# Feed-forward input of a two-layer decoder in float32: seven block products in place of eight

## The chip, the cores and the metric

One core of one Trainium2 chip runs the whole program as one launch. The metric is the device time in microseconds (us), median of several runs. Engines are named TensorE (PE in the rows; PEld is its loading of weights), VectorE (DVE), ScalarE (ACT), GpSimd (POOL) and SyncE (SP). SBUF is the on-chip memory of 128 partitions, PSUM the memory into which TensorE accumulates.

## What is computed

Two decoder layers, for a prompt of 512 tokens and eight single tokens ("samples") with the same weights. Each layer is a mixer (attention and mLSTM heads, or a gated recurrence) and a feed-forward part, each followed by a layer norm. The change touches the feed-forward part alone:

```
u = x*(1+scale(c)) + shift(c)
gate, up = split(u @ w_ffn_in[li], 2)          w_ffn_in[li]: 1024 x 5632
y = (silu(gate) * up) @ w_ffn_out[li]          w_ffn_out[li]: 2816 x 1024
x = LayerNorm(ALPHA*x + (1+gate(c))*y)
```

All arithmetic is float32 in its result. TensorE multiplies a shortened float32 (fp32r), so each operand is split into a high part and a low part (operand less high part), and each product is three matmuls: high x high, high x low, low x high.

## The kernel before

**Layout.** Features lie on the partitions. 512 prompt tokens and 8 samples are two halves (`hf` in tensors such as `UH[:, k, hf]`) of 260 columns. The input of a feed-forward part is `UH` (high) and `UL` (low): 8 tiles of 128 features (`k`) by 2 halves by 260.

**Stages.** A layer's feed-forward runs as four stages: `fi{l}0`, `fo{l}0`, `fi{l}1`, `fo{l}1`, for the two halves of the 2816 hidden features. An `fi` stage has 11 chunks. A chunk is 512 KB of `w_ffn_in`: 8 `k` tiles by 128 gate columns and 128 up columns, [128 partitions, 2048]. So there are 44 such chunks. A chunk yields two PSUM groups, gate and up, each [128, 2, 260]; PSUM has four group buffers (`NGRP`).

**One chunk.** SyncE loads it into one of four `raw` buffers. ScalarE's `hi` copies it to `whi` (high part), VectorE's `lo` makes `wlo = raw - whi`, both 2048 elements wide at once; `whi` and `wlo` have two buffers. TensorE's `products` does 8 `k` x 2 groups x 3 x 2 halves = 96 matmuls of 128x128 by 128x260 (L2764). Then ScalarE makes `silb = silu(gate)` from PSUM (L1326), VectorE `hb = up * silb` (L2258) and a copy of one element (L2261), ScalarE the high part `HH` (L1336), VectorE the low part `HL` (L2266). `HH` and `HL` feed the `fo` stage.

**What sets the order.** Nothing is scheduled at run time: each engine runs its instructions in the order in which the code writes them, and semaphores tie the engines (`wait_ge`, `then_inc`). `settled` makes an engine wait for its own last operation. Per chunk `c` VectorE's list is: product, tiny copy, low part of chunk `c+2`, low part of `h`. ScalarE's: SiLU, high part of chunk `c+2`, in the first `fi` stage of a layer the scaling of one residual tile (`keep`, L1260), high part of `h`.

**The start of a layer's feed-forward.** The first two chunks of `fi{l}0` are split ahead into buffers of their own and are multiplied one token half at a time (`first_two_by_halves`, matmuls in L2773), while the layer norm before still makes the second half: per tile `t` GpSimd centers (L862), VectorE makes `gn` (L2204), ScalarE the high part `UH` (L1246), VectorE the low part `UL` (L2211). When these are done GpSimd's `ln_keep` multiplies the eight residual tiles by `rstd` (L874, 520 elements each), one after the other.

## Time and profile before

| | |
|---|---|
| median of 3 runs | 1520.35 us (1518.74 to 1520.53) |
| span of the profiled execution | 1520.7 us (no other time of its own is given) |
| TensorE busy, matmuls | 1411.2 us (93%), 12244 |
| VectorE busy | 789.2 us (52%) |
| ScalarE busy | 533.7 us (35%) |
| GpSimd busy | 324.1 us (21%) |
| mean granted clock of TensorE | 0.965 |
| bytes moved by DMA | 175.06 MB, mean 115 GB/s |

The span runs from the first to the last instruction. A busy share is an average over stages with different limits; matmuls are pipelined and overlap in the records, so the distance between two of them is shorter than the duration of one. The granted clock is 1.00 at 2.4 GHz and 0.50 at 1.2 GHz. A row of a view names the line of the kernel, the engine, the operation, what is written from what, and its shape.

### The profile page before, as it was taken

To read this page: it belongs to the slowest core of one execution; us is meant where nothing else is said; L and a number is where in the kernel's file an instruction comes from. 1 tells how busy PE (TensorE), PEld (TensorE's weight loads), DVE (VectorE), ACT (ScalarE), POOL (GpSimd) and SP (SyncE) were. 2 spreads that over 40 slices of the span, in tenths; PEclk is the share of its full clock that TensorE was granted. 3 is DMA by queue.
4 is the path that set the end of the run, shared out by engine and by line. 5 is a ranking of instruction groups with operands and counts; after the bars stand their busy time and mean duration, and the time that the engine had idled before them with its cause. 6 is when DMAs were issued, how large, how long until landed. Compare 5 with 4: busy or idle time off the path is not lost.

```text
span 1520.7 us, 29446 instructions
## 1 busy us (share of the span) xinstructions
PE 1411.2 (93%) x12244; PEld 1350.3 (89%) x12244; DVE 789.2 (52%) x1183; ACT 533.7 (35%) x760; POOL 324.1 (21%) x303
## 2 busy tenths in 40 slices
PE   4999987889898999999999999997989999999996
PEld 4899976656697999999999889997979999999995
DVE  4533258764657532333324788897674333333346
ACT  1311152334432432113223446883443321232224
POOL 2000031122054300000003537363641000000054
PEclk8899998889998999999999999998999999999999
DMA  9632287668630332343322312222603224432211
GB/s 312 216 110 57 84 282 247 228 230 290 214 106 7 84 84 67 91 135 84 85 66 87 110 42 80 88 70 55 184 1 111 76 66 122 111 84 76 67 39 57
DMA packets 213503, 175.06 MB, mean 115 GB/s; under 512 B 9079, under 2 KB 183932, under 8 KB 213252
## 3 DMA queue, kind: packets, MB, share of 16 engines
q1 hardware_dynamic: 208448, 160.13, 34.3%
q0 software_dynamic: 4800, 13.23, 2.6%
q8 instruction: 81, 1.33, 0.4%
q14 instruction: 34, 0.28, 0.1%
q10 hardware_dynamic: 140, 0.09, 0.0%
HBM read 167.87 MB, written 5.63 MB: 114 GB/s over the span
## 4 chain that ended last, share of the span: by engine, by line
PE 53%; DVE 12%; ACT 3%; issue 1%; POOL 0%; DVEq 0%; ACTq 0%; POOLq 0%
PE ps L2764 44%; PE ps L2793 4%; PE ps L2773 4%; DVE gn L2204 2%; DVE wlo L1990 2%; DVE UL L2211 1%; DVE xc L2322 1%; DVE rstd L2177 1%; ACT whi L1179 1%; DVE xc L2357 1%; DVE xc L2356 1%; DVE qT L2342 0%; DVE tv L2169 0%; ACT xT L1253 0%; DVE xT L2154 0%
## 5 line engine op out<-in xcount | busy, mean ns | idle before, releaser
L2764 PE MATMUL ps<-UH,whi 128*128 128x260 f32 x1840 | 371.8, 283 | 9.4 <-DVE wlo L1990 9.4
L2764 PE MATMUL ps<-UH,wlo 128*128 128x260 f32 x1840 | 371.2, 283 | 0.0
L2764 PE MATMUL ps<-UL,whi 128*128 128x260 f32 x1840 | 370.7, 283 | 0.0
L1179 ACT ACTIVATE whi<-raw 128x2048 fp32r<-128x2048 f32 (+3 forms) x104 | 178.0, 1712 | 441.0 <-PE ps L2764 388.6
L2764 PEld LDWEIGHTS ps<-UH,whi 128*128 128x128 f32 x1840 | 284.3, 189 | 11.2 <-DVE wlo L1990 8.5
L2764 PEld LDWEIGHTS ps<-UH,wlo 128*128 128x128 f32 x1840 | 284.2, 189 | 0.0
L2764 PEld LDWEIGHTS ps<-UL,whi 128*128 128x128 f32 x1840 | 283.4, 189 | 0.0
L1990 DVE TENSOR_TENSOR wlo<-raw,whi 128x2048 fp32r<-128x2048 f32 (+3 forms) x104 | 224.9, 2162 | 80.8 <-ACT whi L1179 79.0
L2258 DVE TENSOR_TENSOR hb<-ps,silb 128x520 f32<-128x520 f32 x44 | 30.8, 699 | 268.0 <-PE ps L2764 247.9
L830 POOL COPY accS<-xT 128x520 f32<-128x520 f32 x4 | 2.5, 621 | 622.2 <-DVE xT L2136 622.2
L2764 PE MATMUL ps<-HH,whi 128*128 128x260 f32 x484 | 97.4, 283 | 0.0
L2764 PE MATMUL ps<-HH,wlo 128*128 128x260 f32 x484 | 97.2, 282 | 0.0
L2764 PE MATMUL ps<-HL,whi 128*128 128x260 f32 x484 | 97.1, 282 | 0.0
L2133 DVE TENSOR_TENSOR stmp<-ps,modT 128x8 f32<-128x8 f32 x36 | 6.0, 166 | 133.2 <-PE ps L2764 116.8
L2764 PEld LDWEIGHTS ps<-HH,whi 128*128 128x128 f32 x484 | 74.6, 189 | 0.0
L2764 PEld LDWEIGHTS ps<-HL,whi 128*128 128x128 f32 x484 | 74.5, 188 | 0.0
L2764 PEld LDWEIGHTS ps<-HH,wlo 128*128 128x128 f32 x484 | 74.3, 188 | 0.0
L1326 ACT ACTIVATE silb<-ps 128x520 f32<-128x520 f32 x44 | 26.7, 606 | 127.1 <-PE ps L2764 109.3
L727 POOL DMA_DIRECT2D page<-in_cache_k x16 | 8.8, 548 | 231.2 <-PE ps L2465 124.7
L862 POOL TENSOR_TENSOR xT<-xT,mu 128x256 f32<-128x256 f32 x64 | 47.4, 741 | 49.8 <-ACT mu L1227 45.4
L2938 PE MATMUL ps<-raw,cF 128*32 128x128 f32 x1536 | 49.2, 283 | 6.3 <-DVE ctmp L1649 2.9
L2938 PEld LDWEIGHTS ps<-raw,cF 128*32 128x32 f32 x1536 | 42.3, 114 | 13.2 <-DVE ctmp L1649 3.7
(510 smaller groups left out, 2586.2 us busy)
## 6 DMA issues: line engine op xcount, KB each, us to landing
raw<-in_w_ada SPq DMA_DIRECT2D x96, 512.0 KB, 6.7
raw<-in_w_ffn_in SPq DMA_DIRECT2D x88, 512.0 KB, 5.1
raw<-in_w_in_even SPq DMA_DIRECT2D x24, 512.0 KB, 4.8
raw<-in_w_ffn_out SPq DMA_DIRECT2D x32, 384.0 KB, 4.0
raw<-in_w_ffn_out SPq DMA_DIRECT2D x32, 320.0 KB, 3.4
...
```

The source lines that it names most:

```text
L862: pool.tensor_tensor(x, x, mu[:, hf, 0:HALF], ALU.subtract).then_inc(d_ready, 1)
L1179: ins = nc.scalar.activation(whi[w % 2][:, 0:f], raw[c % NRAW][:, 0:f], ACT.Identity)
L1326: ins = nc.scalar.activation(silb[c % 2][:], pT(g), ACT.Silu)
L1990: ins = v.tensor_tensor(wl_[:, 0:f], raw[c % NRAW][:, 0:f], wh[:, 0:f].bitcast(F32), ALU.subtract)
L2177: v.reciprocal(rstd[:, hf], tv[:, hf]).then_inc(rstd_ready, 1)
L2204: v.scalar_tensor_tensor(gn[:, t], xT[:, t, hf, 0:HALF], gain, rstd[:, hf, 0:HALF], ALU.mult, ALU.mult).then_inc(n_ready, 1)
L2211: v.scalar_tensor_tensor(UL[:, t, hf, 0:HALF], gn[:, t], B9[:, r + 1, t, 0:1], UH[:, t, hf, 0:HALF].bitcast(F32), ALU.add, ALU.subtract).t ...
L2258: v.tensor_tensor(hb[c % 2][:], pT(g), silb[c % 2][:], ALU.mult).then_inc(h_ready, 1)
L2764: ins = T.matmul(ps(g)[:, hf, 0:HT], wt(k, m), x[:, k, hf], start=(k == 0 and wt is wh and x is xh), stop=(k == s.k - 1 and wt is wl_))
L2773: ins = T.matmul(ps(g)[:, hf, 0:HT], wt(k, m), xt[:, k, hf], start=(k == 0 and wt is wh and xt is xh), stop=(k == s.k - 1 and wt is wl_), ...
L2793: ins = T.matmul(ps(g)[:, hf, 0:HT], w(k, m), x[:, k, hf], start=(i == 0 and w is wh and x is xh), stop=(i == s.k - 1 and w is wl_))
L2938: ins = T.matmul(ps(g)[32 * j:32 * j + 32, 0, 0:P], cF[:, 4 * e + k], raw[gc % NRAW][:, w0:w0 + P], start=(e == 0 and k == 0), stop=(e == ...
```

## The change

Every chunk of the `fi` stages except the first two of `fi00` and `fi10` (40 of 44) is taken as a product of 2 x 2 blocks: the weights by `k` half (`a11`, `a12` for gate, `a21`, `a22` for up) and the tokens by `k` half and token half. Seven products of 4 `k` tiles are made in place of eight (Winograd's form of Strassen's scheme), from four sums of weight blocks and four sums of token blocks, and running sums of the products give the four output blocks.

- **Products.** `seven_products` on TensorE: product `b` is 4 `k` x 3 = 12 matmuls of the same shape, 84 in a chunk. Products 0, 2, 4 and 6 accumulate in the first half of the up group's PSUM buffer, 1 and 3 in its second half, 5 in the gate group's. Between them intermediate sums are taken out: products 2, 3 and 4 wait for ScalarE's `copy_product` (j = 0, 1, 2), product 6 for VectorE's `add22`.
- **Weight splits.** High and low parts are made per block of 512 (`hi7`, `lo7`). The seven blocks of one chunk fill both `whi` buffers, so the next chunk's block `b` can only be written after this chunk's product `b`.
- **Weight sums.** Block 1 is `a21 + a22`, block 4 `a11 - a21`: GpSimd's `weight_sum`, which for the next chunk waits until the low part of block 3 is made (and, for the first chunk of `fi{l}1`, until the `fo` stage before has ended). Blocks 2 and 3 come from differences that VectorE makes in `lo7` behind the low parts 0 and 1.
- **Token sums.** Once per layer GpSimd's `token_sum` makes four sums of [128, 4, 260] (1040 elements), with high parts by ScalarE (`token_high`) and low parts by VectorE (`token_low`) between the work of the first three chunks. For this `gn` is kept for both halves.
- **After the products.** Three adds from PSUM on VectorE (`add12`, `add22`, `add11`, 260 elements), one SiLU of 520 elements in SBUF (`silu_sums`), two products of 260 and a memset (`gated_sums`).
- **Residual.** GpSimd's eight multiplications (`keep_normalized`) now follow one by one on the weight sums of chunks 3 to 10, and ScalarE's `keep` goes to chunks 3 to 10.
- SyncE frees a `raw` buffer after the seventh low part; the `fo` stages are as before, but the splits of `fi{l}1`'s first chunk stand in the last two chunks of `fo{l}0`.

```diff
+    split_seven = [st[f"fi{l}{hf}"].chunks[c] for l in range(2) for hf in range(2) for c in range(2 * (1 - hf), 11)]
+    seven_index = {c: i for i, c in enumerate(split_seven)}
+    split_chunks = [c for c in range(n_chunks) if not is_ada(c) and c not in seven_index]
...
+        def seven_source(c, b):
+            r = raw[c % NRAW][:].rearrange("p (k g m) -> p k g m", k=8, g=2)
+            a11, a12, a21, a22 = r[:, 0:4, 0], r[:, 4:8, 0], r[:, 0:4, 1], r[:, 4:8, 1]
+            return (a11, wsum[:], a11, wsum[:], a21, a12, a22)[b]
...
+            def weight_sum(n, part):
+                i = seven_index[n]
+                a11, a12, a21, a22 = (seven_source(n, b) for b in (0, 5, 4, 6))
+                if part == 0:
+                    pool.wait_ge(raw_loaded[n % NRAW], 32 * (n // NRAW + 1))
+                    if holder[n][1] not in seven_index:
+                        slot_free(pool, n, 1)
+                    if i >= 1:
+                        pool.wait_ge(seven_lo, 7 * i - 3)
+                    ins = pool.tensor_tensor(wsum[:], a21, a22, ALU.add)
+                else:
+                    ins = pool.tensor_tensor(a21, a11, a21, ALU.subtract)
+                ins.then_inc(wsum_ready, 1)
+                settled(pool, wsum_ready)
...
+                token_sum(r, 0)
+                token_sum(r, 1)
+                token_sum(r, 2)
+                token_sum(r, 3)
...
+                    for part in range(2):
+                        weight_sum(n0[3 + t], part)
                     keep_normalized(t)
+                for n in n1:
+                    for part in range(2):
+                        weight_sum(n, part)
...
+            def hi7(c, b):
+                i = seven_index[c]
+                act.wait_ge(raw_loaded[c % NRAW], 32 * (c // NRAW + 1))
+                block_free(act, c, b)
+                if b in (1, 4):
+                    act.wait_ge(wsum_ready, 2 * i + (1 if b == 1 else 2))
+                if b in (2, 3):
+                    act.wait_ge(wdiff_ready, 2 * i + b - 1)
+                nc.scalar.activation(seven_block(b)[0], seven_source(c, b), ACT.Identity).then_inc(seven_hi, 1)
+                settled(act, seven_hi)
...
+                    for c in range(first, s.n):
+                        k = k0 + c
+                        n = ch[c + 1] if c + 1 < s.n else None
+                        copy_product(s, c, k, 0)
+                        if c > 0:
+                            high_h(s, c - 1, k - 1)
+                        if n is not None:
+                            hi7(n, 0)
+                        copy_product(s, c, k, 1)
+                        if n is not None:
+                            hi7(n, 1)
+                        copy_product(s, c, k, 2)
+                        if n is not None:
+                            for b in range(2, 5):
+                                hi7(n, b)
+                        else:
+                            hi(f0)
+                        silu_sums(s, c)
+                        if n is not None:
+                            hi7(n, 5)
+                        if hf == 0 and 3 <= c < 3 + KD:
+                            keep(2 * l, c - 3)
+                        if n is not None:
+                            hi7(n, 6)
+                    high_h(s, s.n - 1, k0 + s.n - 1)
+                    hi(f0 + 1)
                     s = st[f"fo{l}{hf}"]
                     for c in range(s.n):
...
+            def lo7(c, b):
+                high, low = seven_block(b)
+                dve.wait_ge(seven_hi, 7 * seven_index[c] + b + 1)
+                v.tensor_tensor(low, seven_source(c, b), high.bitcast(F32), ALU.subtract).then_inc(seven_lo, 1)
+                settled(dve, seven_lo)
+                if b < 2:
+                    a11, a12 = seven_source(c, 0), seven_source(c, 5)
+                    dve.wait_ge(wsum_ready, 2 * seven_index[c] + 2)
+                    if b == 0:
+                        ins = v.tensor_tensor(a11, wsum[:], a11, ALU.subtract)
+                    else:
+                        ins = v.tensor_tensor(wsum[:], a12, a11, ALU.subtract)
+                    ins.then_inc(wdiff_ready, 1)
+                    settled(dve, wdiff_ready)
...
+                    for c in range(first, s.n):
+                        k = k0 + c
+                        n = ch[c + 1] if c + 1 < s.n else None
+                        if n is not None:
+                            lo7(n, 0)
+                        if c > 0:
+                            low_h(s, c - 1, k - 1)
+                        if n is not None:
+                            lo7(n, 1)
+                            lo7(n, 2)
+                        add12(s, c)
+                        add22(s, c)
+                        if n is not None:
+                            lo7(n, 3)
+                            lo7(n, 4)
+                        else:
+                            lo(f0)
+                        add11(s, c)
+                        if n is not None:
+                            lo7(n, 5)
+                        gated_sums(s, c, k)
+                        if n is not None:
+                            lo7(n, 6)
+                    low_h(s, s.n - 1, k0 + s.n - 1)
+                    lo(f0 + 1)
                     if l == 0 and hf == 1:
...
+            def gated_sums(s, c, k):
+                i = seven_index[s.chunks[c]]
+                g = s.g0 + 2 * c + 1
+                sil, h = ff_buffers(s, c)
+                dve.wait_ge(silu_ready, i + 1)
+                link(v.tensor_tensor(h[:, 1], h[:, 1], sil[:, 1], ALU.mult))
+                wait_filled(dve, g)
+                free(v.tensor_tensor(h[:, 0], ps(g)[:, 0, 0:HT], sil[:, 0], ALU.mult), g)
+                dve.wait_ge(freed[g % NGRP], g // NGRP + 1)
+                v.memset(sml[:, 5:6], 0.0).then_inc(h_ready, 1)
+                settled(dve, h_ready)
...
+                i = seven_index[s.chunks[c]]
+                def later(per):
+                    return 0 if it is None else it * per
+                ga, gb_ = s.g0 + 2 * c, s.g0 + 2 * c + 1
+                for b in range(7):
+                    if b == 0:
+                        begin(gb_, it, 1)
+                    if b == 5:
+                        begin(ga, it, 1)
+                    if b in (2, 3, 4):
+                        pe.wait_ge(copied, 3 * i + b - 1 + later(6))
+                    if b == 6:
+                        pe.wait_ge(u3_used, i + 1 + later(2))
+                    pe.wait_ge(seven_lo, 7 * i + b + 1 + later(14))
+                    if tokens_new is not None and b in (1, 6):
+                        pe.wait_ge(t_lo, 10 * tokens_new + (1 if b == 1 else 10))
+                    out = ps(ga)[:, 0, 0:HT] if b == 5 else ps(gb_)[:, int(b in (1, 3)), 0:HT]
+                    wh, wl_ = seven_block(b)
+                    for k in range(4):
+                        if tokens_new is not None and b in (2, 4):
+                            pe.wait_ge(t_lo, 10 * tokens_new + 2 * b - 3 + k + 1)
+                        xh, xl = token_block(b, k)
+                        for wt, x in ((wh, xh), (wh, xl), (wl_, xh)):
+                            ins = T.matmul(out, wt[:, k], x, start=(b in (0, 1, 5) and k == 0 and wt is wh and x is xh),
+                                           stop=(k == 3 and wt is wl_), skip_group_check=True)
+                    if b < 5:
+                        ins.then_inc(product_filled, 1)
+                    else:
+                        done(ins)
...
```

**In the order of VectorE** (before, two of the equal chunks of `fi00`). `hb` is the product with SiLU, `HL` the low part of `h`:

```order
L2258 TENSOR_TENSOR hb_141<-ps,silb_139 128x520 [waits psum_freed3,psum_filled,hlo_ready]
L2261 COPY sml<-ps 1x1 [waits h_ready]
L1990 TENSOR_TENSOR wlo<-raw,whi 128x2048 [waits hi_done,psum_freed0]
L2266 TENSOR_TENSOR HL<-hb_141,HH 128x520 [waits hhi_ready,lo_done]
L2258 TENSOR_TENSOR hb_140<-ps,silb_138 128x520 [waits psum_freed1,psum_filled,hlo_ready]
```

In these five rows stand one whole chunk and the start of the next: four operations per chunk.

**In the order of VectorE** (with the change, one chunk of `fi00` from the memset that ends the chunk before to `add22`, and a part of what follows; L2247 is a low part of a weight block, L2253 and L2255 are the weight differences, L2554 `add12`, L2562 `add22`):

```order
L2585 MEMSET sml 128x1 [waits psum_freed2]
L2247 TENSOR_TENSOR wlo<-raw,whi 128x512 [waits seven_hi,h_ready]
L2247 TENSOR_TENSOR wlo<-raw,whi 128x512 [waits seven_hi,seven_lo]
L2253 TENSOR_TENSOR raw<-wsum,raw 128x4x128 [waits weight_sums_ready,seven_lo]
L2530 TENSOR_TENSOR HL<-hb_141,HH 128x520 [waits hhi_ready,weight_differences_ready]
L2247 TENSOR_TENSOR wlo<-wsum,whi 128x512 [waits seven_hi,hlo_ready]
L2255 TENSOR_TENSOR wsum<-raw 128x512 [waits weight_sums_ready,seven_lo]
L2247 TENSOR_TENSOR wlo<-raw,whi 128x512 [waits seven_hi,weight_differences_ready]
L2554 TENSOR_TENSOR silb_140<-ps,silb_140 128x260 [waits product_copied,product_filled,seven_lo]
L2562 TENSOR_TENSOR hb_142<-ps,hb_142 128x260 [waits product_filled,pre_ready]
L2247 TENSOR_TENSOR wlo<-wsum,whi 128x512 [waits seven_hi,u3_used]
```

The low parts of the next chunk's blocks are now spread over the chunk, each behind its own high part (`seven_hi`). The rest of the chunk is:

```order
L2247 TENSOR_TENSOR wlo<-raw,whi 128x512 [waits seven_hi,seven_lo]
L2570 TENSOR_TENSOR silb_140<-ps,silb_140 128x260 [waits psum_filled,seven_lo]
L2572 COPY sml<-ps 1x1 [waits pre_ready]
L2247 TENSOR_TENSOR wlo<-raw,whi 128x512 [waits seven_hi,psum_freed3]
L2581 TENSOR_TENSOR hb_142<-hb_142,silb_140 128x260 [waits silu_of_sums,seven_lo]
L2583 TENSOR_TENSOR hb_142<-ps,silb_140 128x260 [waits psum_filled,dve_step]
L2585 MEMSET sml 128x1 [waits psum_freed0]
```

L2570 is `add11`, L2581 and L2583 are the two products of `gated_sums`. The low part of block 5 stands between `add11` and these.

**In the order of ScalarE** (with the change, one chunk of `fi00` from the first copy of a product; L1329 is a high part of a weight block, L1513 `copy_product`, L1480 `high_h`, L1521 `silu_sums`, L1409 `keep`):

```order
L1513 ACTIVATE silb_140<-ps 128x260 [waits h_ready,token_sums,product_filled,seven_hi]
L1480 ACTIVATE HH<-hb_141 128x520 [waits h_ready,product_copied]
L1329 ACTIVATE whi<-raw 128x512 [waits product_filled,raw_loaded3,hhi_ready]
L1513 ACTIVATE hb_142<-ps 128x260 [waits hlo_ready,product_filled,seven_hi]
L1329 ACTIVATE whi<-wsum 128x512 [waits product_filled,weight_sums_ready,raw_loaded3,product_copied]
L1513 ACTIVATE silb_140<-ps 128x260 [waits product_filled,seven_hi]
L1329 ACTIVATE whi<-raw 128x512 [waits product_filled,weight_differences_ready,raw_loaded3,product_copied]
L1329 ACTIVATE whi<-wsum 128x512 [waits product_filled,weight_differences_ready,raw_loaded3,seven_hi]
L1329 ACTIVATE whi<-raw 128x512 [waits product_filled,weight_sums_ready,raw_loaded3,seven_hi]
L1521 ACTIVATE silb_140<-silb_140 128x520 [waits pre_ready,seven_hi]
L1329 ACTIVATE whi<-raw 128x512 [waits psum_filled,raw_loaded3,silu_of_sums]
L1409 ACTIVATE xT<-xT,lnA 128x520 [waits normalized_kept,seven_hi]
```

Row 2 (`high_h`) waits for the memset of VectorE's rows above and stands ahead of block 0's high part; `silu_sums` waits for `add11` (`pre_ready`) and stands ahead of block 5's.

## Rows read from the trace of the kernel before

**Rows 1.** The page: busy time, share of the span and instructions of each engine.

```profile
PE 1411.2 (93%) x12244; PEld 1350.3 (89%) x12244; DVE 789.2 (52%) x1183; ACT 533.7 (35%) x760; POOL 324.1 (21%) x303
```

**Rows 2.** The chain that ended last, from 495 us on: start, us, what.

```profile
505.09 104.04 PE ps L2764 x864
609.13 7.93 PE ps L2793 x66
...
672.32 11.50 PE ps L2793 x96
683.82 115.33 PE ps L2764 x960
799.15 7.93 PE ps L2793 x66
```

**Rows 3.** Windows: length, busy PE, PEld, DVE, ACT, POOL; PEclk, DMA share, GB/s.

```profile
505.00:609.00 104.00, 103.91 (x865) 103.91 (x866) 36.56 (x37) 32.69 (x35) 7.65 (x4) 1.00 0.31 86
```

**Rows 4.** Groups of VectorE by shape: count, busy us, mean ns, idle before.

```profile
L2342 DVE TENSOR_TENSOR qT<-qT,xc 128x520 f32<-128x520 f32 x10 | 7.0, 701 | 1.6 <-ACT qT L1418 1.2
...
L2261 DVE COPY sml<-ps 1x1 f32<-1x1 f32 x44 | 6.5, 147 | 4.5
...
L1920 DVE TENSOR_TENSOR ML<-mxb,MH 128x512 fp32r<-128x512 f32 x8 | 5.5, 692 | 0.3
...
L2167 DVE TENSOR_TENSOR tv<-ps,tv 128x260 f32<-128x260 f32 x8 | 3.4, 428 | 22.4 <-ACT tv L1229 22.4
...
L2298 DVE MEMSET sml<- 128x1 f32 x12 | 0.7, 59 | 2.0 <-DVE proj L2295 2.0
```

**Rows 5.** Groups of ScalarE by shape.

```profile
L1336 ACT ACTIVATE HH<-hb 128x520 fp32r<-128x520 f32 x44 | 28.2, 641 | 27.3 <-DVE hb L2258 26.1
...
L1260 ACT ACTIVATE xT<-xT,lnA 128x520 f32<-128x520 f32 x24 | 19.8, 824 | 0.8
...
L1179 ACT ACTIVATE whi<-raw 128x1024 fp32r<-128x1024 f32 x5 | 5.3, 1061 | 0.2
...
L1140 ACT ACTIVATE MH<-mxb 128x512 fp32r<-128x512 f32 x8 | 5.1, 632 | 7.8 <-DVE mxb L1914 7.8
...
L1227 ACT ACTIVATE mu<-ps 128x260 f32<-128x260 f32 x8 | 3.1, 388 | 17.0 <-PE ps L2867 17.0
```

**Rows 6.** Groups of GpSimd by shape.

```profile
L862 POOL TENSOR_TENSOR xT<-xT,mu 128x256 f32<-128x256 f32 x64 | 47.4, 741 | 49.8 <-ACT mu L1227 45.4
...
L765 POOL TENSOR_TENSOR cmd<-cm,cn 128x512 f32<-128x512 f32 x4 | 5.1, 1270 | 58.6 <-ACT cm L981 58.6
```

**Rows 7.** VectorE in order of time: start, duration, what, [idle <-releaser].

```profile
496.65 0.48 DVE L2211 SCALAR_TENSOR_TENSOR UL<-gn,B,UH 128x256 fp32r<-128x256 f32 x1 [0.18 <-ACT UH L1246]
...
501.90 3.06 DVE L1990 TENSOR_TENSOR wlo<-raw,whi 128x2048 fp32r<-128x2048 f32 x1 [0.97 <-ACT whi L1179]
504.99 1.68 DVE L2266 TENSOR_TENSOR HL<-hb,HH 128x520 fp32r<-128x520 f32 x1
506.71 0.70 DVE L2258 TENSOR_TENSOR hb<-ps,silb 128x520 f32<-128x520 f32 x1
507.51 0.15 DVE L2261 COPY sml<-ps 1x1 f32<-1x1 f32 x1
507.70 2.30 DVE L1990 TENSOR_TENSOR wlo<-raw,whi 128x2048 fp32r<-128x2048 f32 x1
```

**Rows 8.** ScalarE in order of time, at the same place.

```profile
496.04 0.51 ACT L1246 ACTIVATE UH<-gn,B 128x256 fp32r<-128x256 f32 x1 [0.54 <-DVE gn L2204]
```

**Rows 9.** GpSimd in order of time in the same stretch.

```profile
497.31 8.81 POOL L874 TENSOR_TENSOR xT<-xT,rstd 128x520 f32<-128x520 f32 x5 [8.64 <-DVE UL L2211]
...
502.89 3.23 POOL L874 TENSOR_TENSOR xT<-xT,rstd 128x520 f32<-128x520 f32 x1
```

**Rows 10.** Busy time by engine in two short stretches in which TensorE pauses.

```profile
476.00:479.00 3.00, 2.59 (x12) 2.59 (x13) 2.79 (x7) 1.46 (x3) 0.00 (x0) 0.50 0.01 3
1002.00:1008.00 6.00, 4.70 (x40) 4.49 (x38) 5.89 (x4) 5.81 (x9) 5.76 (x4) 1.00 0.01 3
```

349 lines of the change are left out of this document (291 added, 58 removed).

## The prediction

> **What bounds the kernel now.** I began with the page's busy line: TensorE is busy for 93% of the span, VectorE for half of it [rows 1]. A share is an average, so I went to the chain of waits for the stages that change. There each of the four feed-forward input stages is one unbroken piece of matmuls [rows 2]: from 683.82 us, 960 matmuls take 115.33 us, 0.1201 us each, so a chunk of 96 takes 11.53 us. The windows agree: from 505 to 609 us TensorE idles 0.09 us, at full granted clock (2.4 GHz), and VectorE works 36.56 us of 104 [rows 3]. These stages are bound by TensorE, and a matmul less saves 0.12 us as long as everything else keeps up. A changed chunk has 84 matmuls in 7 products of 1.441 us: 10.09 us. In 40 chunks 57.7 us could go. What must be read is whether the other engines keep up with 10.09 us.
>
> **What VectorE does per chunk.** Before: one low part of 2048 elements, a product of 520, a tiny copy, a low part of 520. After, by the order shown above: 7 low parts and 2 weight differences of 512, a low part of 520, three sums of 260 that read PSUM, two products of 260, the tiny copy and a memset. From [rows 4]: 9 x 0.692 + 0.70 + 5 x 0.428 + 0.147 + 0.059 = 9.27 us. Between two operations lie 0.03 us, after one that reads PSUM 0.10 us (504.96 to 504.99, 507.41 to 507.51 in [rows 7]): 17 gaps, about 0.8 us. So VectorE alone needs 10.07 us, as long as TensorE. Cutting one operation into seven costs it six times the fixed part of 0.16 us (0.692 us for 512 against 2.30 us for 2048).
>
> **What ScalarE adds.** Its own sum fits: 7 high parts of 0.63, three copies of 0.39, a SiLU and a high part of 0.64, and in the first stage 0.82 for the kept residual, under 8.6 us [rows 5]. But each engine works its list strictly in order, and two places of the lists make a ring. (a) ScalarE makes the high part of the next chunk's block 0 behind `high_h` of the chunk before, which waits for VectorE's memset; VectorE meanwhile has one low part (0.72) where ScalarE needs 0.10 + 0.64 + 0.03 + 0.63 + 0.10 = 1.50 us: VectorE idles 0.8 us. (b) The high part of block 5 stands behind `silu_sums`, which waits for VectorE's `add11`; behind `add11` VectorE has only the copy: 0.10 + 0.64 + 0.04 + 0.63 + 0.10 = 1.5 us, idle 1.2 us. The hand-over of 0.10 us is from ScalarE's end at 496.55 to VectorE's start at 496.65 [rows 7, 8]. One turn of the ring is 10.07 + 0.8 + 1.2, about **12.0 us**, without TensorE in it. TensorE isn't part of it: products 2, 3 and 4 wait for ScalarE's copies and product 6 for `add22`, together under 2.5 us of pauses in 12, none above 1 us.
>
> **What GpSimd adds.** GpSimd's operation with two inputs takes 0.741 us at 256 and 1.270 us at 512 elements [rows 6], so 2.4 us at 1040. While it runs, a VectorE operation with both inputs in SBUF is held: the low part at 504.99 took 1.68 us for 0.70, that at 501.90 took 3.06 us for 2.30; and GpSimd's own took 3.23 us at 502.89 for 1.3 [rows 7, 9]. The product at 506.71, with one input in PSUM, took its 0.70 us. They exclude each other for about 1.0 us per GpSimd operation of 520 (its time less 0.3). For the change: the two weight sums of a chunk start behind the low part of block 3. The first falls under `add11`, the copy and the idle time of (b). The second holds block 5's low part for about 0.43 us: **12.45 us**. In the first stage of a layer a third GpSimd operation, the residual's, comes right behind and holds the product with SiLU for 0.95 us: **13.4 us** in the six chunks where it meets the full ring. The bounds of a hold are 0 and 1.0 us each; 0.43 and 0.95 are what the order gives. The Trainium skill (SBUF — State Buffer, "Who interferes with whom") has the loser blocked for the winner's whole instruction; by that each exposed hold would be up to 0.27 us longer and the sum about 7 us higher.
>
> **The sum**, per layer. First stage (chunks 2 to 10), counted from the end of the last token low part (497.13 us, [rows 7]):
> - Weight sums of chunk 2 and the first token sum now run on GpSimd while VectorE makes the second half's tokens, the path that sets the start: holds of 1.0 + 1.0 + 2.1, so 4.0 us later (0 to 4.1).
> - From there to chunk 2's memset VectorE has some 38 operations: 13 low parts and 4 differences at 0.72, four parts of the token sums of 1040 and 520 elements (2 x 1.27, 2 x 0.73), 8 of 260 at 0.52, two gated products with copies 1.96, sums, products, copy and memset 2.8: 25.2 us. Holds by two token sums and five smaller operations: 8.2. Idle at SiLU's table load: 1.2. Together 34.6 us.
> - Chunks 3 to 8: 6 x 13.4 = 80.4. Chunk 9, no sums running: 12.0. Then TensorE ends the stage 7.1 us later (product 3 at 1.3, four products).
> Sum 4.0 + 34.6 + 80.4 + 12.0 + 7.1 = 138.1 us, against 609.13 - 497.13 = 112.0 [rows 2, 7]: +26.1.
>
> Second stage: GpSimd's first weight sum waits until the stage before has ended, so block 1 is late by 3 us, and VectorE's list up to chunk 0's memset comes to 22 us from the stage's start. Then 8 x 12.45 + 12.0 + 7.1: 140.7 us, against 799.15 - 672.32 = 126.8 [rows 2]: +13.9.
>
> Both layers: 2 x 40.0 = +80 us. DMA moves the same bytes; its share is 0.31 [rows 3], and a raw buffer is freed a chunk's fraction later with four of them in rotation: nothing. The output stages keep their order: nothing. The span is 1520.7 us and the median of the runs 1520.35, so what lies around the span is below what I can tell: 1520.7 + 80 = **1600 us**, slower by 5.3%.
>
> **The rivals.**
> 1. *The holds cost nothing* (GpSimd always falls into the ring's idle time). For: the idle times are as long as two holds. Against: the order puts the second sum at block 5. Chunks of 12.0, starts 4 + 6 us shorter: about +16 per layer, 1553 us.
> 2. *TensorE stays the bound* (other side: faster). Mechanism: the ring is shorter than 10.09 us, because hand-overs overlap or short operations cost VectorE less than 0.69. It decides once the ring falls by 1.9 us in all stages. Then the starts still cost: in the first stage 4.0 + 26.7 (TensorE's end of chunk 2, by VectorE's list up to `add22`, plus product 6) + 8 x 10.09 = 111.4 against 112.0, nothing; the second stage gains 11 x 1.44 less a start of 5.3: 10.5. Two layers: -22, 1499 us; with the starts hidden too, 1463. Against: every duration in the ring has its own row, and VectorE's 10.07 us leave no room.
> 3. *The granted clock falls.* A stretch with long waits on VectorE ran at half clock (1.2 GHz; 0.50 from 476 us), one with 4.7 busy in 6 us did not (1.00) [rows 10]. At half clock a product takes 2.88 us and a chunk 20.2 us: if one chunk in five ran so, 8 x 7.5 = 60 us more, 1660. The Trainium skill (TensorE: Matmul & The Clock Gate, "HAM oscillation") warns of just such pauses repeated each pass. The pauses here are under 1 us, like those of the stretch at 1.00.
>
> **How the numbers follow.** Forecast (ring with holds; 1553 with none, 1616 if the second sum always holds a full 1.0 us, 1625 with 2 us more in each start) 0.68; rival 1, or a ring somewhat shorter still (1525 to 1553), 0.14; rival 2 0.12; rival 3 0.06. The range, 1535 to 1625, leaves out rivals 2 and 3 and the part of rival 1 that would be no change: 2 in 10. Within 0.2% (3 us, what a measurement of this kernel can tell) only a ring of about 11.5 us with short starts would come: 0.03, taken from rival 1's share. Faster 0.12, same 0.03, slower 0.85.
>
> **What would show it.** In the profile after: 480 matmuls fewer at 0.12 us each; TensorE with pauses of 2 to 3 us per chunk in these stages, put down to the sum before product 6 and to the copies; the product with SiLU once per 12.4 us (second stage) and 13.4 us (first); low parts of 0.69 us, some of 1.1 to 1.7; VectorE busy over 80% there; waits of VectorE for ScalarE at blocks 0 and 5. I am wrong if TensorE runs these stages without pauses, or if the chunk takes under 11.5 us: then (a) or (b) was not a wait. If the chunk is right but the total isn't, the starts were mis-sized.

## The result, and the profile after

The changed kernel takes 1605.32 us in the median (1603.03 to 1606.37, four runs), beside 1520.32 us for the kernel before on the same chip. The ratio is 1.0559, with a 95% interval of 1.0544 to 1.0574: slower by 85 us. The forecast was 1600 us with a range of 1535 to 1625. The span of the profiled execution is 1603.4 us and the mean granted clock 0.947, against 1520.7 us and 0.965.

The busy line of the page of the changed kernel, engine by engine, to be set beside [rows 1]:

```profile
PE 1393.8 (87%) x11764; PEld 1315.3 (82%) x11764; DVE 1064.8 (66%) x1723; ACT 694.4 (43%) x1140; POOL 460.7 (29%) x397
```

TensorE has 480 matmuls fewer and is still busy for 87% of a longer span; VectorE has 540 instructions more and 276 us more to do. VectorE's share of 66% doesn't point to it as the bound; the chain of waits does. These are its pieces from the end of the first stage of layer 0 on (start, us, what):

```profile
625.39 7.45 PE ps L3306 x60
632.84 7.89 PE ps L3177 x66
640.73 55.27 PE ps L3148 x462
696.22 1.30 POOL wsum L955
697.59 1.28 POOL raw L957
...
1307.09 7.44 PE ps L3306 x60
1314.53 7.89 PE ps L3177 x66
...
1510.91 6.00 PE ps L3306 x48
```

In the stages of the change the long pieces of matmuls of [rows 2], 104.04 and 115.33 us, are gone; only the last 48 or 60 matmuls of a stage (L3306) are one piece, and ahead of them the chain steps through VectorE and ScalarE. The output stages are as they were: 462 matmuls in 55.27 us, 55.25 before.

Here is one turn of the ring, from one chunk's end to the next, in the first stage. The rows are VectorE's of the changed kernel in order of time (start, us, what, [idle before <-releaser]); L2247 are the low parts, L2253 and L2255 the weight differences, L2554, L2562 and L2570 the three sums from PSUM, L2581 and L2583 the gated products, L2585 the memset that ends a chunk:

```profile
559.98 0.06 DVE L2585 MEMSET sml<- 128x1 f32 x1
560.08 0.69 DVE L2247 TENSOR_TENSOR wlo<-raw,whi 128x512 fp32r<-128x512 f32 x1
561.54 0.69 DVE L2247 TENSOR_TENSOR wlo<-raw,whi 128x512 fp32r<-128x512 f32 x1 [0.77 <-ACT whi L1329]
562.27 0.69 DVE L2253 TENSOR_TENSOR raw<-wsum,raw 128x512 f32<-128x512 f32 x1
...
566.84 0.69 DVE L2247 TENSOR_TENSOR wlo<-wsum,whi 128x512 fp32r<-128x512 f32 x1
567.56 0.69 DVE L2247 TENSOR_TENSOR wlo<-raw,whi 128x512 fp32r<-128x512 f32 x1
568.29 0.43 DVE L2570 TENSOR_TENSOR silb<-ps,silb 128x260 f32<-128x260 f32 x1
568.75 0.15 DVE L2572 COPY sml<-ps 1x1 f32<-1x1 f32 x1
570.22 1.11 DVE L2247 TENSOR_TENSOR wlo<-raw,whi 128x512 fp32r<-128x512 f32 x1 [1.32 <-ACT whi L1329]
571.36 1.40 DVE L2581 TENSOR_TENSOR hb<-hb,silb 128x260 f32<-128x260 f32 x1
572.80 0.43 DVE L2583 TENSOR_TENSOR hb<-ps,silb 128x260 f32<-128x260 f32 x1
573.29 0.06 DVE L2585 MEMSET sml<- 128x1 f32 x1
```

ScalarE at (b) of the same turn, and GpSimd's three operations of that chunk:

```profile
568.81 0.64 ACT L1521 ACTIVATE silb<-silb 128x520 f32<-128x520 f32 x1 [2.25 <-DVE silb L2570]
569.48 0.63 ACT L1329 ACTIVATE whi<-raw 128x512 fp32r<-128x512 f32 x1
```

```profile
567.70 1.72 POOL L955 TENSOR_TENSOR wsum<-raw 128x512 f32<-128x512 f32 x1 [8.53 <-DVE wlo L2247]
569.49 1.29 POOL L957 TENSOR_TENSOR raw<-raw 128x512 f32<-128x512 f32 x1
570.86 1.62 POOL L1012 TENSOR_TENSOR xT<-xT,rstd 128x520 f32<-128x520 f32 x1
```

The memsets are 13.31 us apart (559.98 to 573.29); this distance is called the period below. It is made of 9.8 us of work and small gaps, 0.77 us idle for the high part of block 0, 1.32 us idle for that of block 5, and two operations that GpSimd holds: the low part of block 5 takes 1.11 us in place of 0.69, the product with SiLU 1.40 in place of 0.43. Each of the two begins while a GpSimd operation runs (569.49 + 1.29 = 570.78; 570.86 + 1.62 = 572.48). In the second stages there is no third GpSimd operation and the period is 12.33 us (742.06 to 754.39). In two turns there VectorE starts the low part of block 5 late: 1.69 us idle ahead of 0.74 us at 752.67, though ScalarE's high part had ended at 752.19, and 1.67 us ahead of 0.76 at 802.26. The turn is no longer for it, since what is lost ahead of the low part is spared in its hold. It isn't the hold itself that shows as a wait: e3 below, whose weight sums read nothing, has the same 1.69 and 1.67 us in the same two chunks (733.55 and 781.86), and there the turns take 12.28 and 12.27 us in place of about 11.93. What delays VectorE in these two chunks stays open.

Busy time by engine in four of its chunks and in five of the second stage (columns as in [rows 3]):

```profile
559.98:613.20 53.22, 43.39 (x338) 40.97 (x338) 42.67 (x68) 30.76 (x52) 18.49 (x12) 1.00 0.23 67
742.06:804.01 61.95, 53.28 (x422) 51.20 (x422) 47.77 (x85) 34.35 (x60) 15.03 (x10) 1.00 0.29 80
```

VectorE is at work for 80% of the first stretch and 77% of the second, where over 80% was forecast. Most of the missing fifth is the two idle times of the ring (2.09 of 13.31 us); the rest is mainly the small gaps between operations. TensorE idles 10 us in 53, at full clock throughout, with pauses of up to 1.4 us where the forecast had none above 1.

### The profile page after: what moved, and what is told of

The parts are those of the page before. It is cut to its first block, busy times and chain, and to the rows that moved or that the text cites. A ratio compares the mean times of both kernels' runs of the same rounds, so it can differ in the third digit from the quotient of the medians.

```text
span 1603.4 us, 30605 instructions
## 1 busy us (share of the span) xinstructions
PE 1393.8 (87%) x11764; PEld 1315.3 (82%) x11764; DVE 1064.8 (66%) x1723; ACT 694.4 (43%) x1140; POOL 460.7 (29%) x397
## 4 chain that ended last, share of the span: by engine, by line
DVE 34%; PE 25%; ACT 10%; issue 3%; POOL 1%; ACTq 0%; DVEq 0%; POOLq 0%
PE ps L3148 14%; DVE wlo L2247 11%; ACT whi L1329 4%; PE ps L3157 4%; PE ps L3177 3%; PE ps L3306 2%; DVE gn L2469 2%; DVE wsum L2255 2%; DVE hb L2581 2%; DVE raw L2253 2%; ACT silb L1521 1%; ACT HH L1480 1%; DVE wlo L2239 1%; DVE xc L2706 1%; DVE UL L2476 1%
## 5 line engine op out<-in xcount | busy, mean ns | idle before, releaser
L3306 PE MATMUL ps<-UH,whi 128*128 128x260 f32 x640 | 189.6, 296 | 59.7 <-ACT hb L1513 46.1
L1316 ACT ACTIVATE whi<-raw 128x1408 fp32r<-128x1408 f32 (+3 forms) x64 | 101.3, 1583 | 242.1 <-PE ps L3148 188.1
L2247 DVE TENSOR_TENSOR wlo<-raw,whi 128x512 fp32r<-128x512 f32 x200 | 155.0, 775 | 74.4 <-ACT whi L1329 69.9
L3306 PE MATMUL ps<-UL,whi 128*128 128x260 f32 x640 | 183.4, 287 | 0.0
L3306 PEld LDWEIGHTS ps<-UH,whi 128*128 128x128 f32 x640 | 123.5, 193 | 72.9 <-issue 65.3
L3306 PE MATMUL ps<-UH,wlo 128*128 128x260 f32 x640 | 183.1, 286 | 0.0
L3306 PE MATMUL ps<-tH,whi 128*128 128x260 f32 x480 | 144.3, 301 | 42.9 <-ACT silb L1513 13.9
L2239 DVE TENSOR_TENSOR wlo<-raw,whi 128x1408 fp32r<-128x1408 f32 (+3 forms) x64 | 131.5, 2054 | 39.1 <-ACT whi L1316 38.4
L1329 ACT ACTIVATE whi<-raw 128x512 fp32r<-128x512 f32 x200 | 126.4, 632 | 42.4 <-DVE raw L2253 16.6
L3306 PE MATMUL ps<-tL,whi 128*128 128x260 f32 x480 | 140.3, 292 | 0.0
L3306 PE MATMUL ps<-tH,wlo 128*128 128x260 f32 x480 | 140.2, 292 | 0.0
L3306 PEld LDWEIGHTS ps<-tH,whi 128*128 128x128 f32 x480 | 94.8, 198 | 48.7 <-issue 31.3
L3306 PEld LDWEIGHTS ps<-UH,wlo 128*128 128x128 f32 x640 | 123.3, 193 | 0.0
L3306 PEld LDWEIGHTS ps<-UL,whi 128*128 128x128 f32 x640 | 123.2, 192 | 0.0
```

What stands on the lines that cost most here:

```text
L1316: ins = nc.scalar.activation(whi[w][:, 0:f], raw[c % NRAW][:, 0:f], ACT.Identity)
L1329: nc.scalar.activation(seven_block(b)[0], seven_source(c, b), ACT.Identity).then_inc(seven_hi, 1)
L2239: ins = v.tensor_tensor(wl_[:, 0:f], raw[c % NRAW][:, 0:f], wh[:, 0:f].bitcast(F32), ALU.subtract)
L2247: v.tensor_tensor(low, seven_source(c, b), high.bitcast(F32), ALU.subtract).then_inc(seven_lo, 1)
L3306: ins = T.matmul(out, wt[:, k], x, start=(b in (0, 1, 5) and k == 0 and wt is wh and x is xh), stop=(k == 3 and wt is wl_), skip_group_che ...
```

## The experiments

The number behind each time is its ratio to the kernel before, with its 95% interval. The kernel before was measured anew beside each set of runs, with medians from 1519.24 to 1520.05 us. Periods are read from the traces.

**1. e1_block5_first** (the changed kernel, one line of ScalarE's list moved)

```diff
                             for b in range(2, 5):
                                 hi7(n, b)
+                            hi7(n, 5)
...
                         silu_sums(s, c)
-                        if n is not None:
-                            hi7(n, 5)
```

> The changed kernel, but ScalarE makes the high part of the next chunk's block 5 ahead of silu_sums instead of behind it; nothing else moves. Ring theory: VectorE no longer waits for ScalarE behind add11, but then meets both holds of GpSimd, so a chunk of the second stage goes from 12.34 to about 12.0 us and one of the first from 13.31 to about 12.0; 2 x (6 x 1.3 + 8 x 0.3) = 20 us less, about 1584 us. Rival (TensorE with its waits for ScalarE's copies is the bound, as the page's largest group of TensorE idle time says): the copies come no earlier, so no change, 1605 us or more.

Measured: 1578.89 us (ratio to the kernel before 1.0397, 1.038 to 1.0415), 26 us less than the changed kernel, with periods of 11.95 and 11.94 us. VectorE at the place of (b):

```profile
564.81 0.15 DVE L2571 COPY sml<-ps 1x1 f32<-1x1 f32 x1
564.99 1.02 DVE L2246 TENSOR_TENSOR wlo<-raw,whi 128x512 fp32r<-128x512 f32 x1
566.05 1.41 DVE L2580 TENSOR_TENSOR hb<-hb,silb 128x260 f32<-128x260 f32 x1
```

The 1.32 us of idle time are gone, and behind the copy comes the low part at once. So (b) was a wait between two lists, as the prediction read it. But the low part now takes 1.02 us: it begins inside GpSimd's first sum (1.70 us from 563.76 on), which had fallen into the idle time. The idle time had hidden a hold.

**2. e2_blocks5_0_first** (on top of it, (a) taken away as well)

```diff
                         copy_product(s, c, k, 0)
-                        if c > 0:
-                            high_h(s, c - 1, k - 1)
                         if n is not None:
                             hi7(n, 0)
+                        if c > 0:
+                            high_h(s, c - 1, k - 1)
```

> As e1_block5_first, and ScalarE also makes the high part of block 0 ahead of high_h of the chunk before. Ring theory: the second idle time of VectorE (0.77 us per chunk) goes too: chunks of about 11.2 us in the second stage and 11.5 in the first, bound by VectorE's own 10 us and the holds; about 1562 us. It stays above the kernel before, because VectorE's list with holds is no shorter than TensorE's 11.53 us was and the starts remain. Rival (TensorE and copies): no change from e1.

Measured: 1556.0 us (1.0249, 1.0229 to 1.0268), periods 11.61 and 11.21 us. VectorE has hardly a wait left in the repeated chunks of these stages (0.30 and 0.28 us in two of them) and is still slower than TensorE's 10.09 us. Two moved lines have given back 49 of the 85 us.

**3. e3_no_weight_sum_reads** (the changed kernel, GpSimd's weight sums left out: memsets, which read nothing, stand in their place)

```diff
-                    ins = pool.tensor_tensor(wsum[:], a21, a22, ALU.add)
+                    ins = pool.memset(wsum[:], 0.0)
                 else:
-                    ins = pool.tensor_tensor(a21, a11, a21, ALU.subtract)
+                    ins = pool.memset(a21, 0.0)
```

> The changed kernel with GpSimd's two weight sums per chunk replaced by memsets of the same places (the sums of weight blocks 1 and 4 are left out, so the products are of other numbers); order and waits unchanged. Hold theory: without SBUF inputs they hold nobody, chunks of 12.0 us in both stages, and the holds in the starts (weight sums of chunks 2, 3, 4, about 5 us a layer) and the wait for the sums at the start of the second stage (about 3 us) go: 1605 - 2 x (6 x 1.3 + 8 x 0.35 + 8) = about 1568 us. Rival (GpSimd only costs where VectorE waits anyway): 1600 us or more.

Measured: 1565.46 us (1.0306, 1.0284 to 1.0327), periods 11.95 and about 11.93 us. In the same place as above:

```profile
560.12 0.69 DVE L2247 TENSOR_TENSOR wlo<-raw,whi 128x512 fp32r<-128x512 f32 x1 [1.32 <-ACT whi L1329]
560.85 0.43 DVE L2581 TENSOR_TENSOR hb<-hb,silb 128x260 f32<-128x260 f32 x1
```

The idle time stays at 1.32 us and the holds vanish: the low part takes 0.69 us and the product 0.43. The ring and the holds are two separate costs. The residual's operation, which does read, now runs at 558.78 for 1.30 us, inside the idle time, and meets neither; ScalarE's rewrite of the residual is still in its place, so it isn't what made the first stage's period the longer one. The memsets are also shorter than the sums, and at this place they are over before the low part begins; that they hold nobody is seen elsewhere in the chunk. Two engines at work at once don't exclude each other by that alone: a memset of 0.53 us ran at 569.53 in the middle of the low part of 0.69 us at 569.41, and neither grew. The 11.95 us are the bare ring, for which the prediction had 12.0.

**4. e4_two_of_three_matmuls** (the changed kernel with a third of its matmuls left out in these stages)

```diff
-                        for wt, x in ((wh, xh), (wh, xl), (wl_, xh)):
+                        for wt, x in ((wh, xh), (wl_, xh)):
```

> The changed kernel with the matmuls high weights x low tokens left out of the seven products (56 matmuls per chunk instead of 84, 6.7 us of TensorE time instead of 10.1); order and waits unchanged. Ring theory: the chunks stay at 12.3 and 13.3 us, only the last four products of a stage and a little of the starts get shorter: 1590 to 1600 us. Rival (TensorE is still the bound, with pauses added): up to 40 x 28 x 0.12 = 134 us less, and at least half of that.

Measured: 1598.16 us (1.0521, 1.0496 to 1.0546). With 1120 matmuls fewer, the kernel gains 7 us. The same stretch as in the windows above:

```profile
560.00:613.20 53.20, 38.59 (x227) 36.88 (x225) 42.66 (x69) 30.70 (x52) 18.41 (x12) 0.74 0.24 67
```

227 matmuls stand in place of 338, and the granted clock has gone down to 0.74, so a part of the stretch ran at 1.2 GHz, and the period is 13.27 us as before. Because of the lower clock TensorE's busy time fell by less than its matmuls, from 43.39 to 38.59 us. Still, had TensorE set the period, these 4.8 us would have shortened it, and it hasn't moved by more than 0.04 us. Together with e1 and e2, which leave TensorE its work and shorten the period by up to 1.7 us, this shows that TensorE isn't the bound of these stages.

**5. e5_blocks56_together** (on e2: the high and the low part of blocks 5 and 6, which lie side by side, made in one operation of 1024 elements each)

```diff
+                if b == 6:
+                    nc.scalar.activation(last_blocks_of(0), last_source(c), ACT.Identity).then_inc(seven_hi, 2)
+                    settled(act, seven_hi, 2)
+                    return
...
-                        if n is not None:
-                            lo7(n, 5)
                         gated_sums(s, c, k)
```

> On top of e2_blocks5_0_first: the high parts of blocks 5 and 6 of a chunk are one operation of 1024 elements, the low parts too, both at the place of block 6 (behind silu_sums on ScalarE, behind the memset on VectorE). Ring theory: VectorE loses one operation (0.2 us) and the low part that stood behind add11; GpSimd's first sum then falls wholly under add11, the copy and the wait for SiLU. Chunks of about 10.8 us in the second stage, 11.4 in the first, about 1535 us. Rival (by now TensorE with its waits is the bound, since 10.1 us of products and pauses are nearly as long): less than 8 us under e2.

Measured: 1564.16 us (1.0304, 1.0278 to 1.033), periods 11.80 and 11.47 us. The expectation was wrong, in sign too: 8 us slower than e2. VectorE around (b), then GpSimd:

```profile
705.46 0.15 DVE L2585 COPY sml<-ps 1x1 f32<-1x1 f32 x1
706.26 1.52 DVE L2594 TENSOR_TENSOR hb<-hb,silb 128x260 f32<-128x260 f32 x1 [0.65 <-ACT silb L1533]
```

```profile
704.41 1.71 POOL L963 TENSOR_TENSOR wsum<-raw 128x512 f32<-128x512 f32 x1 [6.63 <-DVE wlo L2260]
706.20 1.29 POOL L965 TENSOR_TENSOR raw<-raw 128x512 f32<-128x512 f32 x1
```

The merged operation does take 1.23 us in place of twice 0.69. But with block 5 gone, nothing stands between the copy and the product with SiLU: VectorE idles 0.65 us, and then the product meets GpSimd's second sum, which began 0.06 us ahead of it, and takes 1.52 in place of 0.43 us.

**6. e6_two_sum_buffers** (on e5: the first sum has two buffers and is started by the second weight difference, earlier in the chunk; the second sum is started by the low part of block 3, as before; and the sums of the second stage's first chunk no longer wait for the end of the output stage)

```diff
+                    if chunk_stage[n].name[3] == "1" and n == chunk_stage[n].c0:
+                        wait_filled(pool, chunk_last_use(n - 5))
...
                     if i >= 1:
-                        pool.wait_ge(seven_lo, 7 * i - 3)
-                    ins = pool.tensor_tensor(wsum[:], a21, a22, ALU.add)
+                        pool.wait_ge(wdiff_ready, 2 * i)
+                    ins = pool.tensor_tensor(wsum_of(n)[:], a21, a22, ALU.add)
                 else:
+                    if i >= 1:
+                        pool.wait_ge(seven_lo, 7 * i - 3)
```

> On top of e5_blocks56_together: the weight sum of blocks 1 and 3 has two buffers, so that GpSimd's first sum of the next chunk starts behind VectorE's second difference and runs under the two adds that read PSUM, and only the second starts behind the low part of block 3; the sums of the second stage's first chunk are made in the stage before. Hold theory: hardly a hold is left in the second stage, chunks of about 10.4 us there and 10.8 in the first, and the second stage starts 3 us earlier: about 1515 us, level with the kernel before. Rival (the place of a GpSimd operation doesn't matter, only its length): no change from e5.

Measured: 1529.9 us (1.007, 1.0044 to 1.0096), periods 11.53 and 10.49 us. 34 us less for no instruction less, and by two causes of about the same size. The first is the holds: the first sum now lies mostly under the sums from PSUM, and the second under a low part that had begun ahead of it, the last sum, the copy and the wait for SiLU; the shorter chunks are worth about 10 us a layer. The second is the earlier sums of the second stage's first chunk: from the last memset of the first stage to the first one of the second it is 73.19 us in place of 82.09 in layer 0, and 73.48 in place of 81.99 in layer 1, where 3 us a layer were expected. The total is 15 us short of the expectation all the same. The first stage's period, 0.73 us above the 10.8 expected in twelve chunks, accounts for 9 of them, and the rest isn't accounted for. In the first stage the third GpSimd operation came to lie on the product with SiLU, 1.54 us for 0.43.

**7. e7_earlier_starts** (on e6: the sums of each layer's chunk 2 moved ahead, one of them into the layer norm, with memory of their own)

```diff
                 half_sums(r, 1)
+                if r in (0, 2):
...
+                    weight_sum(st[f"fi{r // 2}0"].chunks[2], 0)
                 ln_center(r, 1)
```

> On top of e6_two_sum_buffers: chunk 2 of a layer's first stage has a sum buffer of its own, outside the buffer that layer 1's chunk 1 still uses; its first weight sum is made before the second token half is centered, its second sum and the first token sum only after all of gn. Theory: layer 1's start, which waits for the end of chunk 1 before the first sum, gets some 9 us shorter, layer 0's some 2 us: about 1503 us, faster than the kernel before by about 1%. Rival (the starts are VectorE's list and not this wait): under 3 us less than e6.

Measured: 1522.87 us (1.0029, 1.0009 to 1.0049), 7 us less than e6 and 20 us over the expectation. The traces show what moved: layer 1's start is shorter by 10 us, as the theory had it (chunk 2's memset 367.73 us after the last one of layer 0 in place of 377.77), and layer 0's isn't (530.30 in place of 529.83). The periods are as in e6, 11.52 us in the first stage. So 15 of the 20 us were missing in e6 already.

**8. e8_residual_moved** (on e7: the residual's operations moved out of the first stage)

```diff
                         weight_sum(n0[3 + t], part)
-                    keep_normalized(t)
+                wait_filled(pool, chunk_last_use(n0[-1]))
+                for t in range(KD):
+                    keep_normalized(t)
...
-                        if hf == 0 and 3 <= c < 3 + KD:
-                            keep(2 * l, c - 3)
...
                     for c in range(s.n):
+                        if hf == 0:
+                            keep(2 * l, c)
```

> Edit, on top of e7_earlier_starts: the residual's eight third operations on GpSimd and ScalarE's eight rewrites of the residual leave the chunks 3 to 10 of the first stage and run beside the output stage behind it, where TensorE's 462 matmuls (55.3 us) cover them; the residual's additions then wait tile by tile. In e7's trace the first stage has a period of 11.52 us over six chunks, with the SiLU product held (1.53 in place of 0.43), and the second one of 10.49. Theory (a GpSimd operation holds VectorE's operations with two SBUF inputs, and each hold that meets the list adds its whole length): the six periods become 10.5, so 6 x 1.0 = 6 us a layer, 12 in all: 1522.9 - 12 = 1511, range 1505 to 1516, which would be faster than the kernel before (1520). Rival (the holds only move: they meet VectorE in the output stage and delay the weights' low parts there): the output stage grows by up to 8 us a layer, and the sum stays within 3 us of 1523.

Measured: 1507.64 us (0.9921, 0.9899 to 0.9943), the first stage's period 10.49 us. The rival, that the holds would hurt as much beside the output stage, is out: from the first stage's last memset to the second's first one it is 72.53 us in layer 0 where e7 had 73.19, and from 617 to 675 us TensorE is busy without a gap while VectorE works 26.59 of 58 us. This is the first version that beats the kernel before.

**9. e9_changed_kernel_residual_moved** (the same edit alone, on the changed kernel)

> Edit, on the changed kernel alone and nothing else: the residual's third GpSimd operation and ScalarE's rewrite moved behind the first stage as in e8. Theory: this is the whole difference between the first stage's period (13.31) and the second's (12.33), since the rings are the same; six periods of 0.98 a layer go: 1605.3 - 12 = 1593, range 1589 to 1597, with a first-stage period of 12.3. Rival (the first stage is longer for another reason, such as ScalarE's rewrites or the LayerNorm): the period stays over 12.8 and the time over 1599.

Measured: 1591.11 us (1.0456, 1.0431 to 1.0482), 14 us less than the changed kernel, with a period of 12.33 us in both stages. The place (b) of one chunk:

```profile
568.42 1.10 DVE L2249 TENSOR_TENSOR wlo<-raw,whi 128x512 fp32r<-128x512 f32 x1 [1.32 <-ACT whi L1331]
569.56 0.43 DVE L2585 TENSOR_TENSOR hb<-hb,silb 128x260 f32<-128x260 f32 x1
```

The low part is still held by the second sum (1.10 us), the product no longer (0.43). So the price of the third operation was 1.40 less 0.43, 0.97 us, as the prediction had it (0.95). The edit moves ScalarE's rewrite as well, but e3 has that in its place, and there the product takes 0.43 us and the first stage's period is no longer than the second's.

**10. e10_silu_sum_earlier** (on e8: VectorE's last sum one place ahead)

```diff
                             lo7(n, 3)
-                            lo7(n, 4)
                         else:
                             lo(f0)
                         add11(s, c)
+                        if n is not None:
+                            lo7(n, 4)
                         gated_sums(s, c, k)
```

> Edit, on top of e8: VectorE's last addition of a chunk (what SiLU waits for) stands ahead of the low part of the next chunk's block 4 in place of behind it, so that this low part (0.69 us) fills the 0.65 us in which VectorE waits for SiLU. Theory (VectorE's list sets the period: 10.49 with that idle time): the period falls to TensorE's 10.1, 0.4 us in each of about 36 chunks, 14 us, so some 1497, range 1490 to 1503. Rival (the addition then waits for TensorE's last product, or TensorE for the low part of block 4, which comes 0.5 us later): no gain, 1508 to 1518.

Measured: 1502.9 us (0.9888, 0.9866 to 0.9909), period 10.42 us. The gain over e8 is 5 us in the medians, a third of the 14 expected, and the two sets of runs overlap (e8 1504.68 to 1511.8, e10 1501.31 to 1511.48), so that it is smaller than 14 is shown by the times, and that it isn't zero only by the traces: from first to last memset the four stages are 0.4, 0.6, 0.4 and 0.7 us shorter than in e8, 2.1 us in all. (The traced execution is the slowest of the six, 1511.48 us; it is 10.6 us behind e8's already at the first memset, 539.90 against 529.29, ahead of what the edit touches.) VectorE, then GpSimd:

```profile
745.44 0.15 DVE L2605 COPY sml<-ps 1x1 f32<-1x1 f32 x1
745.62 1.30 DVE L2278 TENSOR_TENSOR wlo<-raw,whi 128x512 fp32r<-128x512 f32 x1
746.96 0.43 DVE L2614 TENSOR_TENSOR hb<-hb,silb 128x260 f32<-128x260 f32 x1
```

```profile
745.08 1.29 POOL L976 TENSOR_TENSOR raw<-raw 128x512 f32<-128x512 f32 x1 [0.69 <-DVE wlo L2278]
```

VectorE no longer idles anywhere in the chunk, but the low part that fills the 0.65 us meets the second sum, which in e8 had begun behind it and had that time for itself, and takes 1.30 us. The gap and the hold were the same 0.6 us: filled, the gap turned into a hold. Compared with the kernel before, this version is 1.1% faster.

**11. e11_changed_kernel_free_first_sum** (the changed kernel, only the place and the wait of the first sum)

```diff
-        wsum = nc.alloc_sbuf_tensor_at("wsum", [P, 4, P], F32, offset=split_at + 4 * (SLOT + 1536))
+        wsums = [nc.alloc_sbuf_tensor_at("wsum", [P, 4, P], F32, offset=split_at + 4 * (SLOT + 1536)), at("wsum2", [P, 4, P], 21 * HTB)]
...
-                    if holder[n][1] not in seven_index:
-                        slot_free(pool, n, 1)
+                    if i % 20 == 1:
+                        slot_free(pool, n - 1, 1)
```

> Edit, on the changed kernel alone: the weight sum of each layer's first seven-product chunk gets memory of its own, so that it no longer waits for TensorE's last matmul on the eight-product chunk ahead of it, whose slot the sum's buffer shares in layer 1 (14.3 us of waiting, until 1174.7, in the changed kernel's trace); it starts when the last tokens are normalized, about 1167.5. Theory (this wait is why layer 1's first stage starts later than layer 0's: 46.1 us against 34.7 from the last low part of the tokens to chunk 2's marker): all that follows there moves up by about 7 us, the 46.1 become 37 to 40, layer 0's 34.7 stays, and the time is 1605.3 - 7 = 1598, range 1594 to 1601. Rival (the token sums of GpSimd, 2.7 us each, that hold VectorE, are the cause, wherever they lie): they only move ahead, the 46.1 stay above 43, and the time over 1602.

Measured: 1581.28 us (1.04, 1.0372 to 1.0428): 24 us less than the changed kernel, where 7 were expected. GpSimd at the start of layer 1 in the changed kernel:

```profile
1174.72 1.29 POOL L955 TENSOR_TENSOR wsum<-raw 128x512 f32<-128x512 f32 x1 [14.30 <-PE ps L3157]
1176.08 1.27 POOL L957 TENSOR_TENSOR raw<-raw 128x512 f32<-128x512 f32 x1
1177.43 2.37 POOL L973 TENSOR_TENSOR ts<-gn,gn 128x1040 f32<-128x1040 f32 x1
```

and in e11, in order of time, ahead of layer 0's second stage and at the start of layer 1's first:

```profile
664.95 1.29 POOL L961 TENSOR_TENSOR wsum<-raw 128x512 f32<-128x512 f32 x1 [53.07 <-DMA raw<-in_w_ffn_in]
...
1158.69 1.53 POOL L961 TENSOR_TENSOR wsum<-raw 128x512 f32<-128x512 f32 x1 [6.21 <-DVE gn L2476]
```

The part that was expected is there: chunk 2's memset of layer 1 comes 38.6 us after the last token's low part in place of 46.1, chunk 3 takes 13.3 us in place of 14.6, and 1.2 us of holds come back in the layer norm; together 7.6 us less. The surprise is in the second stages. The edit also took away their wait for the output stage, and the sum that ran at 696.22 us in the changed kernel runs at 664.95. From the last memset of the first stage to the first one of the second it is 75.09 us in place of 82.97 in layer 0, and in place of 82.93 in layer 1: 7.9 us each, as e6 had shown with 8.9 and 8.5. 7.6 + 2 x 7.9, and 0.4 us at layer 0's start, are the 24 us. That wait guarded nothing: the chunks of the output stage are 1408 elements wide, and the sum's memory begins at 1536 of its slot.

## Why the prediction was right

The sum, stage by stage. The starts and ends are the last low part of the tokens, the memsets of L2585 and TensorE's last piece of the stage before the output stage:

| step | forecast | measured |
|---|---|---|
| holds in the layer norm, layer 0 | 4.0 | 3.8 |
| start to chunk 2's memset, layer 0 | 34.6 | 34.7 |
| the same, layer 1, holds in the layer norm | 34.6 + 4.0 | 46.1 + 0 |
| period, chunks 3 to 8, first stage | 13.4 | 13.31 (chunk 3: 13.7 in layer 0, 14.6 in layer 1) |
| chunk 9 | 12.0 | 11.92 |
| second stage, start to chunk 0's memset | 22 | 21.4 |
| period, second stage | 12.45 | 12.33 |
| second stage in all, layer 0 | 140.7 | 139.5 |

**The bound moved, and where to.** Forecast: from TensorE to a ring of VectorE and ScalarE. e4 shows that it isn't TensorE (a third of the stages' matmuls out, 7 us), e1 and e2 that it is the two places (a) and (b): moving one instruction each gave 26 and 23 us. The idle times are 0.77 us for 0.8 and 1.32 us for 1.2.

**VectorE's own list** is about 0.25 us shorter than forecast (13.31 less 0.77, 1.32, 0.42 and 0.97 is 9.8 us; the step said 10.07). What was mis-sized is the gap of 0.10 us behind operations that read PSUM, taken from one place of [rows 7]: in this list it is 0.03 to 0.04 us (568.29 + 0.43 to 568.75). The longer idle time at (b) made up for half of it.

**The holds** were right in size and place: 0.42 us for 0.43, 0.97 us for 0.95. e3 takes both away and e9 the second alone, and the operations return to 0.69 and 0.43 us. The full exclusion is about 1.0 us per sum: e5's product takes 1.52 us for 0.43, a hold of 1.09 us, behind a GpSimd operation of 1.29 us that began 0.06 us earlier. The Trainium skill (SBUF — State Buffer, "Who interferes with whom") says of VectorE's two-port modes that whoever issues first gets the shared pair "for the whole instruction" and the other one blocks, and that a VectorE instruction with two SBUF inputs contends as well. By that the product would start its work when GpSimd ends, 1.23 us after its own start. The trace is 0.14 us short of it here, and the forecast's rows about 0.27 us.

**Layer 1's start: the step that failed.** "Both layers: 2 x 40.0" took layer 1's start for that of layer 0. But the buffers of their own that the description of the kernel gives to the first two chunks of `fi{l}0` are there in layer 0 alone. In layer 1 these chunks stand in the ordinary slots (`whi` and `wlo`), and the sum's buffer lies in one of them; so GpSimd's first sum waits 14.3 us for the last matmul of chunk 1, and the four token sums, in order behind it, fall on VectorE's busiest stretch (a difference takes 2.89 us for 0.69 at 1177.45). That cost 11.5 us and spared the 4 us of holds in the layer norm. Chunk 3 behind it takes 1.2 us more than the 13.4 forecast, by TensorE's clock (see rival 3). The diff above has the condition in it; the prediction read it only for the second stages. e11 takes the wait away and the 46.1 us become 38.6. The changed kernel's layer norm in layer 0 also began 2.6 us earlier than before, which isn't explained.

**The second stage's start** was right in size (21.4 us for 22) and not in its reason. The prediction laid 3 us of it to GpSimd's wait for the end of the output stage; e11, which takes that wait away, gains 7.9 us.

The account of the 82.7 us between the spans, by TensorE's last piece of each stage: layer 0 first stage +23.7 (632.84 against 609.13, [rows 2]), second +12.7, layer 1 first +34.4, second +12.4, rest -0.5. The forecast was 26.1, 13.9, 26.1 and 13.9. So the misses are -2.4, -1.2, +8.3, -1.5 and -0.5 us, which nearly cancel: that the total is as close as 1605.3 for 1600 is in part luck.

**The rivals.** Rival 1 (holds cost nothing, 1553; its own terms, 6 x 1.4 + 8 x 0.45 + 10 us less in each layer, give 1557): e3 is that kernel for the weight sums and needs 1565; in the changed kernel the holds were real. Rival 2 (TensorE stays the bound): out for the changed kernel. That its time of 1499 us is near to e10's 1502.9 isn't a confirmation, since e10 has other lists, a period of 10.42 us and not 10.09, and other starts; it shows that these same seven products can be run in such a time once the ring is opened and the holds are arranged. Rival 3 (the clock): the stages ran at 1.00 through pauses of up to 1.4 us. The clock fell at the starts (0.90 from 498.40 to 533.00, 0.78 from 1167.70 to 1213.80, where one wait of TensorE is 13.5 us), where VectorE set nearly all of the time; in e4 it fell to 0.74 and left the period as it was. In chunk 3 it did cost something. In layer 1 TensorE starts there after an idle time of 2.80 us and runs at 1.2 GHz, 0.22 us from matmul to matmul in place of 0.12, and VectorE's sum L2562 waits for it:

```profile
1216.00:1221.40 5.40, 5.40 (x26) 5.40 (x27) 3.92 (x7) 1.95 (x4) 0.00 (x0) 0.50 0.70 194
1221.44 0.43 DVE L2562 TENSOR_TENSOR hb<-ps,hb 128x260 f32<-128x260 f32 x1 [1.32 <-PE ps L3306]
```

This chunk takes 14.61 us; in e4, with a third fewer matmuls, it takes 13.28, and in e11 13.30. Layer 0's chunk 3 has the same in small (a wait of 0.42 us at 539.76, with a clock of 0.62 from 536 to 540). So the part of the clock in the 85 us, as far as waits of VectorE show it, is about 1.7 us.
